# First index head's weighted score term made in place by ScalarE instead of by VectorE

## What was changed

For head 0 ScalarE writes the rectified product straight into the columns of `scores`, and then multiplies it there, in place, by the row's weight, waiting for its own first instruction between the two. VectorE no longer works on head 0; it adds heads 1 to 3 as before, and waits for the scaled head 0 before head 1. The two buffers `r` now hold heads 1 to 3 only. The wait for the last group's masks to have left `scores` moves from VectorE to ScalarE. TensorE's jobs are the same.

```diff
@@ -545,7 +545,7 @@
         pe_job, act_job = sem("pe_job1"), sem("act_job1")
         staged, combined = sem("staged"), sem("combined")
         out_s = [sem(f"out_s{s}") for s in range(2)]
-        added = sem("added")
+        added, headed = sem("added"), sem("headed")
         zero_pad, iks_done, we_done = sem("zero_pad"), sem("iks_done"), sem("we_done")
         mask_ready = sem("mask_ready")
         mask_out = [sem(f"mask_out{s}") for s in range(GMAX)]
@@ -586,6 +586,13 @@
 
             tiles = HALVES[h][b]
             return tiles[0] - (HALF if h == 0 else 0), len(tiles)
+        def rows_free(eng, g, c):
+
+            if g:
+                for k, x in enumerate(GROUPS[g - 1]):
+                    if score_col(g - 1, k) < score_col(g, c + 1) and score_col(g, c) < score_col(g - 1, k + 1):
+                        eng.wait_ge(mask_out[k], 16 * sum(1 for x in GROUPS[:g] if k < len(x)))
+
         def write_masks(eng, g):
 
             for k, i in enumerate(GROUPS[g]):
@@ -594,6 +601,10 @@
                    .then_inc(mask_out[k], 16)
         score_jobs = [n for n, j in enumerate(jobs) if j[0] == "score"]
         score_no = {n: m for m, n in enumerate(score_jobs)}
+        add_jobs = [n for n in score_jobs if jobs[n][2]]
+        add_no = {n: m for m, n in enumerate(add_jobs)}
+        head_jobs = [n for n in score_jobs if jobs[n][2] == 0]
+        head_no = {n: m for m, n in enumerate(head_jobs)}
         act_no = lambda n: n + 1 - sum(1 for s in staged_jobs if s[0] <= n)
         block = ctx.enter_context(nc.Block())
 
@@ -653,7 +664,7 @@
             for n, (h, c) in enumerate(uses):
                 if (h, c) == ROWS_AT:
 
-                    sp.wait_ge(added, len(score_jobs))
+                    sp.wait_ge(added, len(add_jobs))
                     sp.dma_start(kn[:, 0:LAST].rearrange("p i n d -> p i (n d)"),
                                  t.nk_p[0, 0, 0:LAST * P].rearrange("(i p) n d -> p i (n d)", p=P)).then_inc(kn_in, 16)
                     sp.dma_start(kn[0:LREM, LAST].rearrange("p n d -> p (n d)"),
@@ -785,10 +796,19 @@
                     else:
                         nc.scalar.activation(ust[:, s, 0:k], u[:, 0:k], ACT.Silu).then_inc(staged, 1)
                 elif job[0] == "score":
-                    m = score_no[n]
-                    if m >= 2:
-                        act.wait_ge(added, m - 1)
-                    nc.scalar.activation(r[:, m % 2, 0:job[4]], u[:, 0:job[4]], ACT.Relu).then_inc(act_job, 1)
+                    _, i, head, a, k = job
+                    if head == 0:
+                        g, c = next((g, x.index(i)) for g, x in enumerate(GROUPS) if i in x)
+                        rows_free(act, g, c)
+                        o = scores[:, score_col(g, c) + a:score_col(g, c) + a + k]
+                        nc.scalar.activation(o, u[:, 0:k], ACT.Relu).then_inc(act_job, 1)
+                        act.wait_ge(act_job, act_no(n))
+                        nc.scalar.activation(o, o, ACT.Copy, scale=mem.iw[:, i, 0:1]).then_inc(headed, 1)
+                    else:
+                        m = add_no[n]
+                        if m >= 2:
+                            act.wait_ge(added, m - 1)
+                        nc.scalar.activation(r[:, m % 2, 0:k], u[:, 0:k], ACT.Relu).then_inc(act_job, 1)
                 elif job[0] == "uT":
                     q = ut_of[job[1:]][0]
                     k = slots(job[1], job[3])[1]
@@ -926,22 +946,16 @@
                 sc = [scores[:, score_col(gno, c):score_col(gno, c) + width(i)] for c, i in enumerate(tiles)]
 
                 for c, i in enumerate(tiles):
-                    if gno:
-
-                        for k, x in enumerate(GROUPS[gno - 1]):
-                            if score_col(gno - 1, k) < score_col(gno, c + 1) and score_col(gno, c) < score_col(gno - 1, k + 1):
-                                dve.wait_ge(mask_out[k], 16 * sum(1 for g in GROUPS[:gno] if k < len(g)))
-                    for head in range(IH):
+                    for head in range(1, IH):
                         for a, n in pieces(i):
-                            dve.wait_ge(act_job, act_no(score_jobs[m]))
-                            if head:
+                            job = add_jobs[m]
+                            dve.wait_ge(act_job, act_no(job))
+                            if head == 1:
+                                dve.wait_ge(headed, head_no[jobs.index(("score", i, 0, a, n))] + 1)
+                            else:
                                 dve.wait_ge(added, m + 1 - len(pieces(i)))
-                            w = mem.iw[:, i, head:head + 1]
                             o = sc[c][:, a:a + n]
-                            if head == 0:
-                                V.tensor_scalar(o, r[:, m % 2, 0:n], w, None, ALU.mult).then_inc(added, 1)
-                            else:
-                                V.scalar_tensor_tensor(o, r[:, m % 2, 0:n], w, o, ALU.mult, ALU.add).then_inc(added, 1)
+                            V.scalar_tensor_tensor(o, r[:, m % 2, 0:n], mem.iw[:, i, head:head + 1], o, ALU.mult, ALU.add).then_inc(added, 1)
                             m += 1
                 dr()
                 for c, i in enumerate(tiles):
```

## The computation

```python
def sparse_attend(q, iq, iw, qpos, k_all, v_all, ik_all, rel_bias, topk):
    s = jnp.einsum('bthd,bsd->bths', iq.astype(jnp.float32), ik_all.astype(jnp.float32))
    score = jnp.einsum('bth,bths->bts', iw.astype(jnp.float32), jax.nn.relu(s))
    admissible = kpos[None, :] <= qpos[:, None]
    score = jnp.where(admissible[None], score, -jnp.inf)
    _, idx = lax.top_k(score, topk)
...
```

## Baseline

| | us |
|---|---|
| time, median of 3 (lowest to highest) | 1612.57 (1610.35 to 1618.23) |
| the profiled execution | 1615.44 |
| its span in the profile | 1613.7 |
| TensorE busy | 1455.1 (90%) |
| VectorE busy | 1010.9 (63%) |
| ScalarE busy | 681.1 (42%) |
| relu of the scores on ScalarE (line 791, 100 of them), busy | 76.7 |

### Its profile

The page is one execution under the profiler, slowest core; times in us unless marked ns, Lnnn a source line. Parts: engine busy times, 40 slices in busy tenths (PEclk is TensorE's granted clock), DMA queues, the critical chain, the costliest instruction groups (busy, mean ns, idle before and its releaser), DMA issues. The chain is left out here.

```text
span 1613.7 us, 27718 instructions
## 1 busy us (share of the span) xinstructions
PE 1455.1 (90%) x10518; PEld 1276.2 (79%) x10518; DVE 1010.9 (63%) x2128; ACT 681.1 (42%) x1108; POOL 400.5 (25%) x264
## 2 busy tenths in 40 slices
PE   5798996997998978999979999999998888689998
PEld 5686896996998967999957888877777766468886
DVE  3342798888999888888843455455766665543322
ACT  4444522225221235223212655556566656563331
POOL 2112132450212750331222101111222342122220
PEclk9998998999999999999986999999999999899999
DMA  7742156130338450312457152351111215475542
GB/s 229 237 126 54 30 110 141 51 111 1 94 85 279 123 155 1 103 52 79 127 152 181 39 121 48 74 120 36 36 54 47 90 57 151 117 182 170 161 157 98
DMA packets 183097, 172.69 MB, mean 107 GB/s; under 512 B 58700, under 2 KB 155092, under 8 KB 182444
## 3 DMA queue, kind: packets, MB, share of 16 engines
q1 hardware_dynamic: 176956, 155.01, 35.1%
q10 hardware_dynamic: 5496, 14.85, 3.0%
q0 software_dynamic: 512, 1.05, 0.2%
HBM read 109.35 MB, written 58.19 MB: 104 GB/s over the span
## 5 line engine op out<-in xcount | busy, mean ns | idle before, releaser
L845 PE MATMUL psum<-xh,wh 128*128 128x384 f32 (+1 forms) x1040 | 344.0, 331 | 25.5 <-ACT hst L782 14.4
L845 PE MATMUL psum<-xh,wl 128*128 128x384 f32 (+1 forms) x1040 | 340.7, 328 | 0.0
L845 PE MATMUL psum<-xl,wh 128*128 128x384 f32 (+1 forms) x1040 | 340.7, 328 | 0.0
L1487 ACT ACTIVATE pts<-psT 128x768 f32<-128x768 f32 (+3 forms) x172 | 150.4, 875 | 218.3 <-PE psT L1772 193.4
L1660 DVE CUSTOM_DVE_ANT_0 L<-psU,mask 128x512 f32<-128x512 f32 (+3 forms) x260 | 148.1, 594 | 121.2 <-PE psU L1762 110.8
L845 PEld LDWEIGHTS psum<-xh,wh 128*128 128x128 f32 x1040 | 196.9, 189 | 28.2 <-ACT hst L782 17.0
L845 PEld LDWEIGHTS psum<-xl,wh 128*128 128x128 f32 x1040 | 197.0, 189 | 0.0
L845 PEld LDWEIGHTS psum<-xh,wl 128*128 128x128 f32 x1040 | 196.8, 189 | 0.0
L995 DVE TENSOR_SCALAR_CACHE_REDUCE hit<-big,T 128x1792 bf16<-128x1792 f32 (+8 forms) x120 | 184.6, 1538 | 11.7 <-issue 0.9
L693 POOL TENSOR_TENSOR wl<-uw,wh 128x1024 fp32r<-128x1024 f32 x44 | 121.5, 2762 | 276.0 <-ACT wh L730 276.0
L1788 PE MATMUL psO<-pts,vs 128*64 128x128 f32 x2176 | 154.3, 282 | 19.0 <-ACT pts L1487 17.9
(11 more groups left out here) (274 smaller groups left out, 2409.9 us busy)
## 6 DMA issues: line engine op xcount, KB each, us to landing
uw<-in_w_in SPq DMA_DIRECT2D x28, 512.0 KB
uw<-in_w_in SPq DMA_DIRECT2D x32, 256.0 KB
qt<-d_q SPq DMA_DIRECT2D x16, 512.0 KB, 4.5
xst<-in_x_prompt SPq DMA_DIRECT2D x15, 512.0 KB, 3.9
xr<-in_x_prompt SPq DMA_DIRECT2D x15, 512.0 KB, 4.5
out_y_prompt<-fin SPq DMA_DIRECT2D x15, 512.0 KB, 3.0
gate<-d_ga SPq DMA_DIRECT2D x17, 256.0 KB, 4.6
d_mix<-mix SPq DMA_DIRECT2D x17, 256.0 KB, 2.2
```

The costliest lines, as they stand in the source:

```text
L845: last = nc.tensor.matmul(u[:, 0:k * P], a[:, w % 2, cc, :], x[:, s0:s0 + k, cc, :], start=(cc == 0 and e == 0), stop=(cc == KC - 1 and e ...
L1487: A.activation(out, src, ACT.Copy).then_inc(act_pt, 1)
```

## Measured

New time over old: 1.0055, so slower.

| | before | after |
|---|---|---|
| time, median of 7 (lowest to highest), us | 1614.70 (1610.35 to 1618.23) | 1621.81 (1620.14 to 1628.01) |
| the profiled execution, us | 1615.44 | 1624.48 |
| its span, us | 1613.7 | 1622.7 |

The ratio is 1.0055, with a 95% interval of 1.0034 to 1.0077: slower, by about 9 us. The two medians lie 7.1 us apart, the two spans 9.0.

The account below looks back on a forecast made before the run. The prediction took the score jobs to be paced by ScalarE and VectorE, with TensorE waiting for PSUM buffers. Group losses of 4.7, 3.1 and 2.1 us, about 10 us, gave 1622 us, range 1613 to 1632.

Parts of the forecast that it names:

- likeliest case: Whole kernel: slower by more than 0.5%, chance 0.58; within 0.5% had 0.37 and faster 0.05.
- only head 0 counts: Score jobs: heads 1 to 3 keep their cycle of 2.44 us per head, so only head 0's time changes.
- Tile 12: Second group, pieces of 1024 and 640 columns: 9.32 us before, 6.5 plus 3.6 or 10.1 us after, 0.8 more.
- VectorE's saved multiplies: Tile 12: the 1.2 us that VectorE saves falls into a time in which it waits.
- nothing hides it and nothing is given back: After the score stretches: the loss of about 10 us is passed on and VectorE's searches start later by as much.
- the strongest rival: Score jobs: ScalarE's 0.8 us waits per head swallow the scaling, VectorE's chain sets the pace, 1604 us; faster had chance 0.05.
- The reason given for this: Behind the first group's scores: TensorE is busy without a gap, so the loss is passed on.
- The sum by group: Three score groups: 4.7, 3.1 and 2.1 us more, about 10 us in all.
- one with a second piece under 400 columns nothing, the narrow tiles 0.1 to 0.8 each: Loss per tile: none with a second piece under 400 columns, 0.1 to 0.8 us for each narrow tile.
- the third term: Third group's score stretch: 2.1 us more.
- The first term: First group's score stretch: 4.7 us more, with about 1.8 us for a tile of two full pieces.
- The mask wait: Second group: ScalarE now waits for the masks, about 1 us within that group's 3.1.

## Review

### Why the prediction was right, and which of its terms were wrong

**The outcome and its cause.** The kernel got slower by 0.55% (ratio 1.0055, interval 1.0034 to 1.0077; 1621.81 us, with 1622 forecast). The forecast's likeliest case was slower by more than 0.5%, at 0.58, with 0.37 for within 0.5%; the interval covers both. The cause is the second pass of ScalarE over head 0's scores. With only that pass moved back to VectorE, in place, and all else of the change kept, the kernel took 0.9958 of the time before (interval 0.9936 to 0.9981), and its three stretches of score work were 16.9 us shorter than those of the changed kernel: the pass on ScalarE costs about 16 us, and the rest of the change wins about 7. With another such pass added on ScalarE the stretches were 20.9 us longer than in the changed kernel, and the timed runs about 28 us; the difference between these two stays open. So the change is a gain of 7 and a loss of 16 us.

**That only head 0 counts: right.** The forecast held that heads 1 to 3 go by one cycle of a buffer of `r` (the ring of two SBUF buffers between ScalarE and VectorE), relu and then add, 2.44 us per head, and that the change leaves it alone. After, it is 2.43 us, with the same wait of 0.8 us of ScalarE in each.

**Tile 12 (pieces of 1024 and 640 columns): right, with two parts of head 0 off.** Forecast were 6.5 us for heads 1 to 3 and 3.6 us for head 0, 10.1 in all against 9.32 before. Measured were 6.36 us (379.89 to 386.25) and 3.56 us (376.33 to 379.89), 9.92 in all. Inside head 0 the forecast had 1.71 us for the two scalings, which took 1.15 + 0.83 = 1.98, and 0.3 us for ScalarE's waits on itself, of which the rows show 0.03 us before each scaling; the two misses nearly cancel. VectorE's saved multiplies became a wait of 2.96 us, as forecast. The Trainium skill has a rule in "ScalarE: Activation LUTs", section "Rules for kernel authors": multiplications belong on VectorE, not on ScalarE. The runs agree; VectorE's multiply of 1024 columns out of the SBUF took 751 ns, ScalarE's 1,152 ns, as in these rows of the groups by form, of the kernel with VectorE multiplying in place and of after (columns: busy us, mean ns of one, idle before):

```profile
L950 DVE TENSOR_SCALAR big<-big,iw 128x1024 f32<-128x1024 f32 x12 | 9.0, 751 | 44.1 <-ACT big L804 44.1
```

```profile
L806 ACT ACTIVATE big<-big,iw 128x1024 f32<-128x1024 f32 x12 | 13.8, 1152 | 0.4
```

But the length of the instruction is only half of it. ScalarE has to evict PSUM for TensorE, and at head 0, once that is out of the ring, it has no wait left in tile 12, while VectorE waits 2.96 us there.

**That nothing hides it and nothing is given back: right, but for one premise.** ScalarE's waits of 0.8 us per head were the strongest rival: that they would swallow the scaling, for 1604 us. They lie between heads 1, 2 and 3, where the ring of two buffers makes them, and ScalarE goes through its jobs in one order. The scaling stands ahead of head 1 and can't move into them; another pass behind it lengthened tile 12 by 1.86 us, about the length of the two added copies. The first stretch ended 5.5 us late, and the second started 5.5 us late. The reason given for this, that TensorE is busy without a gap behind the first group's scores, does not hold. Before, TensorE waits there once for 14.4 us, and after, 11.6 us in two waits, while ScalarE waits for stores to DRAM; this row of ScalarE's timeline of before has the wait of 27.58 us:

```profile
258.07 0.49 ACT L781 ACTIVATE fst<-psum 128x384 f32<-128x384 f32 x1 [27.58 <-DMA d_q<-lst]
```

After, the same instruction starts at 263.66 us, 5.59 us later: the stall moved along with the work ahead of it. That the gap took up none of the delay was not forecast, and in this the prediction was lucky.

**The sum by group: near in total, wrong in two terms.** Forecast were 4.7, 3.1 and 2.1 us, 9.9 in all; measured 5.84, 3.00 and -0.76, 8.1 in all. The step that failed is "one with a second piece under 400 columns nothing, the narrow tiles 0.1 to 0.8 each", from which the third term comes. By the starts of head 0's relus, one tile to the next (for the last tile of a group, to the first reduction):

| tile (columns of its pieces) | before, us | after, us |
|---|---|---|
| 10 (1024 + 384), last of its group | 10.11 | 10.97 |
| 9 (1024 + 256) | 9.69 | 8.95 |
| 8 (1024 + 128) | 9.32 | 8.65 |
| 7 (1024) | 4.76 | 5.47 |
| 6 (896) | 4.84 | 4.88 |
| 5 (768) | 4.40 | 4.33 |
| 4 (640) | 3.83 | 3.76 |
| 3 (512) | 3.32 | 3.20 |
| 2 (384), last of its group | 3.55 | 3.71 |

What was not carried over to these tiles is what head 0 wins by leaving the ring. The working for tile 12 had it: head 0 begins there after 4.88 + 1.62 us. Worked through in the same way, tile 8 comes to about 8.7 us (an estimate: 4.88 + 1.19, then 1.19 of relus, 1.05 + 0.13 of scaling and 0.3) against 9.32 before; the forecast put no difference there. Before, head 0's relu had to wait until VectorE had freed a buffer; after, it starts right behind head 3's relu and needs no buffer. Two rows of ScalarE's timeline of before, tile 8's last relus and tile 7's first:

```profile
604.89 1.19 ACT L791 ACTIVATE uw<-psum 128x1024 f32<-128x1024 f32 x2 [1.24 <-DVE big L944]
607.33 3.01 ACT L791 ACTIVATE uw<-psum 128x1024 f32<-128x1024 f32 x3 [1.25 <-DVE big L944]
```

and the same place of after:

```profile
614.17 1.19 ACT L811 ACTIVATE uw<-psum 128x1024 f32<-128x1024 f32 x2 [1.24 <-DVE big L958]
615.25 1.04 ACT L804 ACTIVATE big<-psum 128x1024 f32<-128x1024 f32 x1
```

From head 3 to the next head 0 it took 2.44 us and takes 1.08: 1.36 us won at this place. It is not the same everywhere: 0.92 us at the end of tile 12 and 0.41 at the end of tile 5. In tiles 9 and 8 it outweighs the scaling, in tiles 6 to 3 the two are within 0.12 us of each other, and in tile 7, with 1024 columns to scale, it does not. The last tile of a group has only the price, since no head 0 follows it. With ScalarE scaling in the third group alone, that stretch was 0.75 us shorter and the kernel's time the same (0.9993, interval 0.9979 to 1.0007).

The first term, 4.7 against 5.84, missed the other way. Tile 15 took 9.24 us before and 11.18 after, 1.94 more with 1.8 forecast. At the border of tiles 16 and 15 about 0.9 us go with TensorE's clock: ScalarE's wait for the first matmuls of tile 15 was 0.53 us before and 1.41 after, at a granted clock (the share of its full clock that TensorE was given) of 1.00 and 0.83 from 163 to 173 us.

That the kernel came within 0.2 us of the forecast is luck. The third term was 2.9 us too high and the first 1.1 too low, and the forecast counted from a time before of 1612.57 us, which became 1614.70 over seven runs.

**The mask wait: right.** It was put at about 1 us, and ScalarE waits 1.41 us for the masks' store at the start of the second stretch; the time between the weight copy and the first relu rose from 1.46 to 2.46 us.

### What to carry to other kernels

An instruction that moves to an engine with a low busy share (42% here) is free only where that engine waits at the place in its order where the work lands; find that wait in the timeline, since waits elsewhere don't help. Look at the two halves of such a change apart: taking head 0 out of the two-buffer ring was worth 0.4% with the multiply left on VectorE, and was hidden by a scaling that cost 1%. What a ring of two buffers sets is the sum of the two engines' steps (for 1024 columns a relu of 1.03 us and an add of 1.28, with about 0.13 for the two handoffs, in the 2.44 us), so a term that doesn't need the ring should go past it.

### What the runs showed of the hardware that was not expected

ScalarE's multiply by a number per row took 1,152 ns for 1024 columns, and its copies of 1024 columns 1,057 ns. The next instruction starts before the end of either: a scaling at 377.38 and the next relu at 378.44 are 1.06 us apart, and with the copy added behind the scaling, the copy at 386.91 and the next relu at 387.88 are 0.97 apart. So the operand per row costs about 0.09 us of ScalarE's time for each instruction. By the Trainium skill, "ScalarE: Activation LUTs", section "What ACT_TABLE_LOAD costs", a per-row pointer operand adds about 93 ns to an activation, and neighbouring activations overlap by about 93 ns; the trace agrees, with 95 ns for the first and 0.09 us for the second.

The granted clock of TensorE falls in the first stretch at places that differ between runs. From 163 to 173 us, around the short matmuls of the sample rows, it was 1.00 in the kernel before and 0.66 in the kernel with ScalarE scaling in the third group only, whose instructions there are those of before; windows of TensorE, first before, then that kernel (columns: window, length, busy us and instructions, granted clock, DMA share, GB/s):

```profile
163.00:173.00 10.00, 9.23 (x53) 1.00 0.00 0
```

```profile
163.00:173.00 10.00, 9.23 (x41) 0.66 0.00 0
```

From 165 to 171 us the kernel with the 0.66 ran at 0.50, the lower of TensorE's two levels (1.2 GHz, where 1.00 is 2.4), though in both kernels TensorE had paused just before: it was busy for 0.23 of the microsecond from 164 us in the one that kept its clock, and for 0.63 in the other. The stretch took 2.8 us more there (42.91 against 40.09). A difference of this size between two traces in the first stretch can therefore be the clock alone, and the 5.84 us of the change were read tile by tile for that reason. What decides when the clock falls was not tried.
